# Three 224-column products in the same PSUM columns, in place of one of 448 and one of 224, in the expert units

## The chip, the cores and the metric

The kernel runs on one core of a Trainium2 chip. The metric is the device time of one execution in microseconds (us), and the time of the kernel before is the median of three runs. A profiled execution is one further run, for which the hardware profiler recorded every instruction.

## The reference, cut to what matters

The reference is a transformer of three layers over 256 tokens of width 1024, in float32. The change touches the last stage alone, a layer with 16384 small experts of which each token uses 8 x 16. For the chosen experts of each token the reference computes

```
hid = jnp.einsum('thkd,td->thk', u[ib], xb)
a = jax.nn.gelu(hid.astype(jnp.float32), approximate=False) * gb
out = jnp.einsum('thk,thkd->td', a.astype(x.dtype), v[ib])
```

where `u` and `v` are tables of 16384 rows of 1024 numbers, `ib` the indices of the chosen experts and `gb` their gates.

## The kernel before, in words

For 224 of the 256 tokens (`T = 224`) the kernel computes all 16384 experts, in 128 units of 128 experts: a unit of `u` is a matrix of 1024 x 128 (512 KB), streamed from HBM, and so is a unit of `v`. The gates of experts that were not chosen are zero. The other 32 tokens fetch their rows by index ("picks"), which the change does not touch.

To keep float32 accuracy from products in fp32r, each operand is split into a high part and a low part, and a product is the sum of three: high x high, high x low, low x high. ACT rounds each half of a weight unit from `ring` to `w_hi` (L1493), and POOL (L684), or DVE in the second half of the expert stage (L2820), subtracts to get `w_lo`. The tokens' parts lie beside each other: `h[:, k, 0]` is the high part and `h[:, k, 1]` the low one.

The expert stage has these parts, in this order:

- early units: 72 units of `u` (`peer_early0`, `peer_early1`), while DVE selects the experts of each token. TensorE (PE) runs `feature_apart` (L799), for each of eight blocks k of 128 rows one product of the high weights with both parts of the tokens (L808, 2 x 224 columns) and one of the low weights with the high part (L809, 224 columns). The first fills columns 0 to 447 of a PSUM bank, the second adds to columns 0 to 223. So high x low stands apart in columns 224 to 447. ACT copies that part to SBUF (L1944), DVE adds it (`summed_early`, L2664), ACT applies Gelu (`activated`, L1937) and frees the bank. After unit 67 PE waits for DVE's selection (`chosen`) and transposes it (L754).
- build units: 56 units of `u` (`peer_build`). In the same loop PE scatters the gates of four tokens at a time with one-hot matrices (`scatter`, L1414, 8 records a unit), and DVE makes the one-hots, weighs the activations, adds the halves (`summed_build`, L2792) and works on picks. ACT copies the low half (L1982) and applies Gelu into `stage` (L1963), which goes to HBM and comes back later.
- late units: 128 units of `v`, written to eight banks (`acc6_0` to `acc6_7`) that all 128 units add to. `late_unit` has for each of eight blocks one product of 2 x 224 columns (L1437) and one of 224 (L1439).
- the end: for each of eight banks DVE copies the left half (L2866), waits, and adds the right half (L2868); PE transposes the result back (L1455 to L1463), DVE adds it to the residual (L2875) and SP stores it.

The order on each engine is written out by hand, and semaphores tie the engines together. `w_hi` and `w_lo` hold four halves, so that ACT and POOL can be at most two units ahead of PE. A product's stationary operand is the weight block, and each matmul instruction is preceded by a load of its own (rows of PEld).

In an earlier stage the same three-part product occurs in two other forms, at a width of 256: `passes` (L771, L776) makes three products of 256 columns into the same columns, and `feature_apart` with `n=256` makes one of 512 and one of 256.

## Time and profile before

| what | value |
|---|---|
| median of 3 runs | 1663.44 us (1662.82 to 1664.09) |
| the profiled execution: its own time | 1665.73 us |
| its span in the trace | 1664.0 us |
| PE busy | 1625.5 us, 98% of the span |
| POOL, DVE, ACT busy | 1128.9, 1049.4, 975.2 us |
| granted TensorE clock, mean | 0.994 of full speed |

The span runs from the first to the last recorded instruction. Busy times of PE are modelled at their ends, since products overlap; the start times are the ones to read for pace. PEld are the loads of the stationary operand, which run beside the products.

### The profile page before, as it was taken

To read this page: it belongs to the slowest core of one execution; us is meant where nothing else is said; L and a number is where in the kernel's file an instruction comes from. 1 tells how busy PE (TensorE), PEld (TensorE's weight loads), DVE (VectorE), ACT (ScalarE), POOL (GpSimd) and SP (SyncE) were. 2 spreads that over 40 slices of the span, in tenths; PEclk is the share of its full clock that TensorE was granted. 3 is DMA by queue.
4 is the path that set the end of the run, shared out by engine and by line. 5 is a ranking of instruction groups with operands and counts; after the bars stand their busy time and mean duration, and the time that the engine had idled before them with its cause. 6 is when DMAs were issued, how large, how long until landed. Compare 5 with 4: busy or idle time off the path is not lost.

```text
span 1664.0 us, 30522 instructions
## 1 busy us (share of the span) xinstructions
PE 1625.5 (98%) x10334; PEld 1485.7 (89%) x10334; DVE 1049.4 (63%) x2326; ACT 975.2 (59%) x1962; POOL 1128.9 (68%) x897
## 2 busy tenths in 40 slices
PE   8999999999999999999999999999999999999998
PEld 7888888889998888799998998988999999999997
DVE  2785433334343333755534399996999988889997
ACT  5555665556465555666644667675555566666664
POOL 8445799998989999886645799997899811111120
PEclk9999999999999999999999999999999999999999
DMA  6323455555545555544343465665777788899994
GB/s 233 102 102 114 152 179 188 188 189 167 188 165 190 188 189 189 169 163 138 127 178 101 135 207 192 205 221 192 236 252 252 248 290 287 269 311 313 332 336 157
DMA packets 104318, 334.38 MB, mean 201 GB/s; under 512 B 12144, under 2 KB 26608, under 8 KB 103952
## 3 DMA queue, kind: packets, MB, share of 16 engines
q1 hardware_dynamic: 94368, 294.99, 52.0%
q0 software_dynamic: 9696, 37.91, 7.5%
q8 instruction: 61, 1.00, 0.3%
q14 instruction: 49, 0.40, 0.1%
q10 hardware_dynamic: 144, 0.08, 0.0%
HBM read 324.90 MB, written 7.47 MB: 200 GB/s over the span
## 4 chain that ended last, share of the span: by engine, by line
PE 80%; POOL 9%; issue 4%; DVE 3%; ACT 2%; DMA 1%; SPq 0%; POOLq 0%; DVEq 0%; ACTq 0%
PE bank L776 27%; PE bank L808 16%; PE bank L1437 13%; POOL w_lo L684 8%; PE bank L809 8%; PE bank L1439 6%; PE bank L1414 3%; PE bank L754 1%; PE bank L1326 1%; DMA ring<-stream 1%; ACT w_hi L1493 1%; PE bank L855 1%; PE bank L869 0%; DVE arena L2261 0%; PE bank L1337 0%
## 5 line engine op out<-in xcount | busy, mean ns | idle before, releaser
L684 POOL TENSOR_TENSOR w_lo<-ring,w_hi 128x512 fp32r<-128x512 f32 x804 | 1042.2, 1313 | 243.6 <-ACT w_hi L1493 209.0
L1493 ACT ACTIVATE w_hi<-ring 128x512 fp32r<-128x512 f32 x1060 | 663.2, 630 | 528.2 <-PE bank L809 247.4
L808 PE MATMUL bank<-h_high_and_low,w_hi 128*128 128x448 f32 (+1 forms) x1728 | 583.3, 388 | 4.5 <-POOL w_lo L684 4.5
L809 PE MATMUL bank<-h_high_and_low,w_lo 128*128 128x224 f32 (+1 forms) x1728 | 467.4, 270 | 0.0
L808 PEld LDWEIGHTS bank<-h_high_and_low,w_hi 128*128 128x128 f32 x1728 | 324.9, 188 | 55.1 <-POOL w_lo L684 6.4
L809 PEld LDWEIGHTS bank<-h_high_and_low,w_lo 128*128 128x128 f32 x1728 | 328.7, 190 | 1.6
L1437 PE MATMUL bank<-A_high_and_low,w_hi 128*128 128x448 f32 x1024 | 321.1, 375 | 1.6 <-ACT mask_parts L1963 1.6
L776 PE MATMUL bank<-h_high_and_low,w_hi 128*128 128x256 f32 x1504 | 286.7, 289 | 4.8 <-POOL w_lo L684 4.1
L1439 PE MATMUL bank<-A_high_and_low,w_lo 128*128 128x224 f32 x1024 | 269.3, 263 | 0.0
L776 PEld LDWEIGHTS bank<-h_high_and_low,w_hi 128*128 128x128 f32 x1504 | 241.6, 195 | 8.1 <-issue 3.8
L776 PE MATMUL bank<-h_high_and_low,w_lo 128*128 128x256 f32 x752 | 215.0, 286 | 0.0
L1437 PEld LDWEIGHTS bank<-A_high_and_low,w_hi 128*128 128x128 f32 x1024 | 191.8, 187 | 16.9 <-DVE A_high_and_low L2827 1.8
L1439 PEld LDWEIGHTS bank<-A_high_and_low,w_lo 128*128 128x128 f32 x1024 | 195.1, 190 | 0.0
L2820 DVE TENSOR_TENSOR w_lo<-ring,w_hi 128x512 fp32r<-128x512 f32 x256 | 176.3, 689 | 26.0 <-ACT w_hi L1493 13.9
L696 POOL DMA_INDIRECT arena<-v_rows,rows x32 | 38.5, 1203 | 186.8 <-DVE arena L2760 154.1
L776 PEld LDWEIGHTS bank<-h_high_and_low,w_lo 128*128 128x128 f32 x752 | 146.5, 195 | 1.0 <-issue 0.7
L776 PE MATMUL bank<-w_hi,A_high_and_low 128*128 128x512 f32 x432 | 143.0, 392 | 0.6 <-DVE A_high_and_low L2453 0.3
L2445 DVE TENSOR_TENSOR bank<-bank,arena 128x256 f32<-128x256 f32 x44 | 19.0, 433 | 146.4 <-ACT arena L1769 146.2
L776 PE MATMUL bank<-w_hi,h_high_and_low 128*128 128x512 f32 (+1 forms) x336 | 102.5, 379 | 2.3 <-POOL w_lo L684 2.0
L776 PEld LDWEIGHTS bank<-w_hi,A_high_and_low 128*128 128x128 f32 x432 | 81.2, 188 | 19.7 <-DVE A_high_and_low L2453 1.2
L2002 ACT ACTIVATE A_high_and_low<-arena 128x224 fp32r<-128x224 f32 x127 | 49.7, 391 | 66.0 <-PE bank L1439 64.4
L776 PE MATMUL bank<-w_lo,A_high_and_low 128*128 128x512 f32 x216 | 84.6, 392 | 0.0
(387 smaller groups left out, 1909.7 us busy)
## 6 DMA issues: line engine op xcount, KB each, us to landing
ring<-stream SPq DMA_DIRECT2D x530, 512.0 KB
spill<-mask_parts SPq DMA_DIRECT2D x56, 112.0 KB
XN<-spill SPq DMA_DIRECT2D x56, 112.0 KB, 5.4
arena<-branch_w POOLq DMA_DIRECT2D x1, 3072.0 KB, 12.6
X<-x SPq DMA_DIRECT2D x2, 512.0 KB, 4.6
arena<-kv_w SPq DMA_DIRECT2D x1, 1024.0 KB, 7.6
out<-X SPq DMA_DIRECT2D x4, 256.0 KB, 2.2
arena<-row POOLq DMA_DIRECT2D x1, 512.0 KB, 5.0
```

The lines of the kernel that those rows point to most:

```text
L684: nc.gpsimd.tensor_tensor(w_lo[:, hs, :], ring[:, slot(phase, e), k * HALF:(k + 1) * HALF], w_hi[:, hs, :].bitcast(F32), ALU.subtract) \
L696: nc.gpsimd.indirect_dma_start(fetched[:, s % FETCH, :], None, (u_rows if s < PICKED else v_rows), bass.IndirectOffsetOnAxis(pick_index[:, ...
L776: last = mm(dst, a, b, start=start and n == 0, stop=stop and n == 2, skip_group_check=True)
L808: mm(dst[:, 0:2 * n], high, h[:, k, :, 0:n], start=k == 0, stop=False, skip_group_check=True)
L809: last = mm(dst[:, 0:n], low, h_hi[:, k, 0:n], start=False, stop=k == KC - 1, skip_group_check=True)
L1414: last = mm(bank(name)[:, n * P:(n + 1) * P], OH1[:, j % 2, n, :], OH2[:, j % 2, n, :], start=True, stop=True)
L1437: mm(dst[:, 0:2 * T], high, A2[:, :, n % 2, 0:T], start=n == 0, stop=False, skip_group_check=True)
L1439: last = mm(dst[:, 0:T], low, A_hi[:, n % 2, 0:T], start=False, stop=n == NKEYS - 1, skip_group_check=True)
L1493: A(w_hi[:, half_slot(phase, e, k), :], ring[:, slot(phase, e), k * HALF:(k + 1) * HALF], ACT.Copy).then_inc(rounded, 1)
L2002: A(A_hi[:, nxt % 2, 0:T], chunk(GATED + nxt if nxt < EARLY else nxt - EARLY), ACT.Copy).then_inc(ev("late_high"), 1)
L2445: chain(V.tensor_tensor(gate[:, 0:S], gate[:, 0:S], LOW[:, q % 2, 0, :], ALU.add))
L2820: V.tensor_tensor(w_lo[:, hs, :], ring[:, slot(phase, e), k * HALF:(k + 1) * HALF], w_hi[:, hs, :].bitcast(F32), ALU.subtract) \
```

## The change

`feature_apart` stays for the earlier stages. In the expert stage a new function, `feature_summed`, takes its place, and the late units are written likewise: high x high, high x low and low x high each have a product of 224 columns, and all three add to columns 0 to 223 of the bank. What copied and added the right halves is gone on ACT and DVE, in all three kinds of units and at the end. Gelu reads the bank after the unit's last product.

```diff
+            def feature_summed(dst, phase, e, i=0):
+                for half in range(2):
+                    pe.wait_ge(*half_split(phase, e, i, half))
+                    for c in range(4):
+                        k = 4 * half + c
+                        high, low = weights(phase, e, half, slice(c * P, (c + 1) * P))
+                        mm(dst[:, 0:T], high, h_hi[:, k, 0:T], start=k == 0, stop=False, skip_group_check=True)
+                        mm(dst[:, 0:T], high, h_lo[:, k, 0:T], start=False, stop=False, skip_group_check=True)
+                        last = mm(dst[:, 0:T], low, h_hi[:, k, 0:T], start=False, stop=k == KC - 1,
+                                  skip_group_check=True)
+                    last.then_inc(halves_used, 1)
...
-                            feature_apart(bank(f"early{q}"), phase, q, i, n=T)
+                            feature_summed(bank(f"early{q}"), phase, q, i)
...
-                        feature_apart(bank(f"build{c % 3}"), "peer_build", g, i, n=T)
+                        feature_summed(bank(f"build{c % 3}"), "peer_build", g, i)
...
-                            mm(dst[:, 0:2 * T], high, A2[:, :, n % 2, 0:T], start=n == 0, stop=False,
+                            mm(dst[:, 0:T], high, A_hi[:, n % 2, 0:T], start=n == 0, stop=False,
+                               skip_group_check=True)
+                            mm(dst[:, 0:T], high, A_lo[:, n % 2, 0:T], start=False, stop=False,
                                skip_group_check=True)
...
                 def activated(u):
-                    act.wait_ge(ev("early_sum"), u + 1)
+                    phase, at = ("peer_early0", u) if u < before_last else ("peer_early1", u - before_last)
+                    act.wait_ge(*unit_used(phase, at % 4, at // 4))
                     A(chunk(GATED + u), bank(f"early{u % 4}")[:, 0:T], ACT.Gelu).then_inc(*frees(f"early{u % 4}"))
...
-                    act.wait_ge(*unit_used(phase, at % 4, at // 4))
-                    A(chunk(GATED + u), bank(f"early{u % 4}")[:, T:2 * T], ACT.Copy).then_inc(ev("early_low"), 1)
-                    if u >= 1:
-                        activated(u - 1)
+                    activated(u)
...
-                    act.wait_ge(*unit_used("peer_build", g, i))
-                    A(stage[:, n % STAGED, :], bank(f"build{n % 3}")[:, T:2 * T], ACT.Copy).then_inc(ev("build_low"), 1)
-                    if n:
-                        staged(n - 1)
-                staged(GATED - 1)
+                    staged(n)
...
-                        dve.wait_ge(*unit_used(phase, u % 4, (u - at) // 4))
-                        dve.wait_ge(ev("early_low"), u + 1)
-                        hidden = bank(f"early{u % 4}")[:, 0:T]
-                        V.tensor_tensor(hidden, hidden, chunk(GATED + u), ALU.add).then_inc(ev("early_sum"), 1)
...
-                    summed_build(n - 2)
...
-                    V.tensor_copy(by_feature[:, k, :], b[:, 0:T]).then_inc(ev("features_copied"), 1)
-                    dve.wait_ge(ev("features_copied"), k + 1)
-                    V.tensor_tensor(by_feature[:, k, :], by_feature[:, k, :], b[:, T:2 * T],
-                                    ALU.add).then_inc(*frees(f"acc6_{k}"))
+                    V.tensor_copy(by_feature[:, k, :], b[:, 0:T]).then_inc(*frees(f"acc6_{k}"))
```

## Rows read from the trace of the kernel before

**Rows 1.** The page: busy us (share) of each engine, and the chain's engines.
```profile
PE 1625.5 (98%) x10334; PEld 1485.7 (89%) x10334; DVE 1049.4 (63%) x2326; ACT 975.2 (59%) x1962; POOL 1128.9 (68%) x897
...
PE 80%; POOL 9%; issue 4%; DVE 3%; ACT 2%; DMA 1%; SPq 0%; POOLq 0%; DVEq 0%; ACTq 0%
```

**Rows 2.** A late stretch by windows: us, busy of each engine, PEclk, DMA share, GB/s.
```profile
1400.00:1500.00 100.00, 100.00 (x640) 95.37 (x640) 83.00 (x137) 61.98 (x121) 14.90 (x13) 1.00 0.86 289
```

**Rows 3.** Late units by line and shape, PE and PEld: count, busy us, mean ns.
```profile
L1437 PE MATMUL bank<-A_high_and_low,w_hi 128*128 128x448 f32 x1024 | 321.1, 375 | 1.6 <-ACT mask_parts L1963 1.6
...
L1437 PEld LDWEIGHTS bank<-A_high_and_low,w_hi 128*128 128x128 f32 x1024 | 191.8, 187 | 16.9 <-DVE A_high_and_low L2827 1.8 <-ACT mask_parts L1963 0.3
```

**Rows 4.** PE in order of time, late units: start us, us, instruction.
```profile
1400.13 0.26 PE L1439 MATMUL bank<-A_high_and_low,w_lo 128*128 128x224 f32 x1
1400.23 0.37 PE L1437 MATMUL bank<-A_high_and_low,w_hi 128*128 128x448 f32 x1
...
1404.93 0.38 PE L1437 MATMUL bank<-A_high_and_low,w_hi 128*128 128x448 f32 x1
```

**Rows 5.** PE in order of time, an earlier stage: triples of 256 columns (L776).
```profile
699.84 0.28 PE L776 MATMUL bank<-w_lo,h_high_and_low 128*128 128x256 f32 x1
...
702.71 0.28 PE L776 MATMUL bank<-w_lo,h_high_and_low 128*128 128x256 f32 x1
```

**Rows 6.** PE in order of time, an earlier stage: 512 and 256 columns by turns.
```profile
304.92 0.40 PE L808 MATMUL bank<-h_high_and_low,w_hi 128*128 128x512 f32 x1
...
307.04 0.40 PE L808 MATMUL bank<-h_high_and_low,w_hi 128*128 128x512 f32 x1
```

**Rows 7.** PE in order of time, an earlier stage: 512 columns alone (L776).
```profile
299.70 0.40 PE L776 MATMUL bank<-w_hi,A_high_and_low 128*128 128x512 f32 x1
...
301.52 0.39 PE L776 MATMUL bank<-w_hi,A_high_and_low 128*128 128x512 f32 x1
```

**Rows 8.** PEld in order of time: loads for products of 2 columns (L1213).
```profile
778.30 2.31 PEld L1213 LDWEIGHTS bank<-tri_and_block,arena 128*128 128x128 f32 x20
```

**Rows 9.** PE in order of time: first early unit, transposes, first build unit.
```profile
943.46 0.47 PE L808 MATMUL bank<-h_high_and_low,w_hi 128*128 128x448 f32 x1
...
1125.41 1.79 PE L754 MATMUL bank<-ident,arena 128*128 128x128 f32 x6 [4.68 <-DVE arena L2728]
...
1138.78 0.45 PE L808 MATMUL bank<-h_high_and_low,w_hi 128*128 128x448 f32 x1
```

**Rows 10.** ACT and POOL in order of time, early units: start, us, [idle before <-releaser].
```profile
1014.31 0.36 ACT L1937 ACTIVATE arena<-bank 128x224 f32<-128x224 f32 x1 [3.43 <-DVE bank L2664]
...
1015.26 15.05 POOL L684 TENSOR_TENSOR w_lo<-ring,w_hi 128x512 fp32r<-128x512 f32 x12 [1.77 <-ACT w_hi L1493]
```

**Rows 11.** Windows behind the transposes (columns as in rows 2).
```profile
1126.00:1129.00 3.00, 2.86 (x11) 2.58 (x11) 0.76 (x3) 0.00 (x0) 0.00 (x0) 0.50 0.02 3
```

**Rows 12.** Groups by line, DVE, early units (943 to 1120 us).
```profile
L2664 DVE TENSOR_TENSOR bank<-bank,arena 128x224 f32<-128x224 f32 x66 | 26.4, 400 | 6.4 <-ACT arena L1944 3.8
```

**Rows 13.** PE in order of time: the first late product.
```profile
1331.90 0.44 PE L1437 MATMUL bank<-A_high_and_low,w_hi 128*128 128x448 f32 x1 [1.58 <-ACT mask_parts L1963]
```

**Rows 14.** DVE and PE in order of time: the end.
```profile
1651.10 0.39 DVE L2866 COPY arena<-bank 128x224 f32<-128x224 f32 x1 [1.18 <-PE bank L1439]
1651.53 0.39 DVE L2868 TENSOR_TENSOR arena<-arena,bank 128x224 f32<-128x224 f32 x1
1652.06 0.39 DVE L2866 COPY arena<-bank 128x224 f32<-128x224 f32 x1
...
1658.77 2.48 DVE L2875 TENSOR_TENSOR X<-X,bank 128x512 f32<-128x512 f32 x4
...
1653.09 1.03 PE L1455 MATMUL bank<-arena,iota 128*128 128x512 f32 x2
1653.96 0.27 PE L1460 MATMUL bank<-ident,arena 128*128 128x128 f32 x1
...
1654.29 0.27 PE L1460 MATMUL bank<-ident,arena 128*128 128x128 f32 x1
```

More of the change, by code:

```diff
@@ L1957, in experts @@
                               ACT.Copy).then_inc(*frees(f"sel{t}"))
-                activated(EARLY - 1)
                 def staged(c):
-                    act.wait_ge(ev("build_sum"), c + 1)
+                    i, g = c // BUILD_GROUPS, c % BUILD_GROUPS
+                    act.wait_ge(*unit_used("peer_build", g, i))
                     A(stage[:, c % STAGED, :], bank(f"build{c % 3}")[:, 0:T],
@@ L2659, in summed_early @@
                     for u in range(len(emitted), min(len(emitted) + n, EARLY)):
-                        phase, at = ("peer_early0", 0) if u < EARLY - 4 else ("peer_early1", EARLY - 4)
-                        dve.wait_ge(*unit_used(phase, u % 4, (u - at) // 4))
-                        dve.wait_ge(ev("early_low"), u + 1)
-                        hidden = bank(f"early{u % 4}")[:, 0:T]
-                        V.tensor_tensor(hidden, hidden, chunk(GATED + u), ALU.add).then_inc(ev("early_sum"), 1)
                         emitted.append(u)
@@ L2784, in weigh @@
                                     ALU.mult).then_inc(*frees(name))
-                def summed_build(n):
-                    i, g = n // BUILD_GROUPS, n % BUILD_GROUPS
-                    dve.wait_ge(*unit_used("peer_build", g, i))
-                    dve.wait_ge(ev("build_low"), n + 1)
-                    hidden = bank(f"build{n % 3}")[:, 0:T]
-                    V.tensor_tensor(hidden, hidden, stage[:, n % STAGED, :], ALU.add).then_inc(ev("build_sum"), 1)
                 one_hots(0)
@@ L2809, in experts @@
                 weigh(GROUPS_OF_4 - 2)
-                summed_build(GROUPS_OF_4 - 2)
                 weigh(GROUPS_OF_4 - 1)
@@ L2840, in experts @@
                 low(0)
-                summed_build(GROUPS_OF_4 - 1)
                 split_unit("peer_late", 1)
```

## The prediction

> **What bounds the kernel now.** I read the page first: PE is busy 98% of the span and makes 80% of the chain that ended last, POOL 9%, DVE 3%, ACT 2% [rows 1]. The reader should see in this that what ACT and DVE lose in this change is off the path nearly everywhere, and that the price of the products themselves decides. Then the windows, for a late stretch: PE has no idle time, and its weight loads are at work 95% of it, so there is little room for more loads [rows 2]. Then the groups, for the counts: as many loads as products, 1024 each [rows 3]; every product brings a load, also where the block is that of the product before. Then PE in order of time, because busy times are modelled and start times are not: from 1400.23 to 1404.93 us lie 15 pairs (448 and 224 columns), 313.3 ns a pair [rows 4].
>
> **What a product of 224 costs alone.** No row has three of them in a run, so I bound the time of a triple from the nearest rows, all at the granted clock of 2.4 GHz.
> - Columns. 512-column products alone start every 227.5 ns (1.82 us for 8) [rows 7]; at 2.4 GHz 512 columns are 213.3 ns, so 14 ns come on top. Triples of 256 take 358.8 ns (2.87 us for 8), 119.6 a product [rows 5], 13 ns over their columns. So a product costs its columns plus about 13.5 ns. These triples use one stationary block twice running, as the new units will, and show no discount for it. For 224 columns this gives 93.3 + 13.5 = 106.8, a triple 320.
> - Loads. Products of two columns can be limited only by their loads: 20 loads in 2.31 us, the last of 0.19 [rows 3, 8], start every 111.5 ns. A triple that is held to this pace takes 335.
> - The rest of the pair. At 13.5 over its columns the product of 448 takes 200.2, which leaves 113.1 of the 313.3 [rows 4] for that of 224. That is more than its columns explain and near the pace of loads. A triple by this: 339.
> - An earlier stage has both forms: 512 and 256 by turns take 353.3 (2.12 us for 6) [rows 6], three of 256 take 358.8 [rows 5]. Splitting costs 5.5 ns there, where a product is still longer than a load.
>
> I take 336 for the triple, since the load row and the rest of the pair agree within 2 ns, and the narrow product is the first in this kernel whose columns take less than a load. Ends: 320 and 339; far ends, below, 300 and 359.
>
> A load's time also has a rule: the Trainium skill, TensorE: Matmul & The Clock Gate, section LDWEIGHTS (loading the stationary operand), says that it is the number of columns over 1.2 GHz, which is 107 ns for 128. The load row has 111.5. By the rule a triple would be an estimated 320, and the sum below near +1 us in place of +32.
>
> **The change part by part.**
> Late units: 128 x 8 triples at 336 for pairs at 313.3, 22.7 ns each: +23.2 us. Nothing else is on the path there: PE is 100% busy, DVE 83%, ACT 62% [rows 2], and all gain time as PE slows.
>
> Build units: 56 x 8 triples, likewise +10.2. The four scatters a unit stay. POOL and DVE get 0.18 us more a unit. The adds and copies of halves that go were beside PE's work, so they give nothing.
>
> Early units: the stretch from the first early product (943.46) to the first build product (1138.78) takes 195.3 us now [rows 9]. Its 72 units at the pair's pace would be 72 x 8 x 0.3133 = 180.5. The other 14.8 us are: the transposes behind unit 67 (1.79 with the tail of the last [rows 9]) and the first scatter, together some 2.2 by my estimate; the wait of 4.68 for DVE's selection [rows 9]; the clock, granted at 0.50 for 3 us after that wait [rows 11], which stretches the next unit by about 1.1; a wait of about 1.5 behind POOL, which had waited 1.77 for ACT, which had waited 3.43 for DVE's add [rows 10]; and 5.3 of small waits, for POOL has no room: 12 halves in 15.05 us are 1.254 each, 2.51 a unit, the pace of PE itself [rows 10].
> After the change ACT no longer waits for DVE, so the 1.5 go. DVE loses 66 adds of 0.40, 26.4 us [rows 12], and PE comes 12 us later to the selection (68 units x 0.18), so the 4.68 go, with the clock's 1.1. A unit at 8 x 336 = 2.69 gives POOL 0.18 of slack, so of the 5.3 I keep 1 (ends 0 and 5). What is late next is PE alone. New stretch: 72 x 2.688 + 2.2 + 1 = 196.7, +1.4 us (ends 0.4 and 5.4). If the triple were 320, a unit would be 2.56, only just over POOL's 2.51; keeping 2 of the small waits, 188.5, so -6.8.
>
> From build to late: PE waits 1.58 for the last banks [rows 13]. A copy, an add and a hand-over go from the chain that frees the last two: -0.5 (ends 0 and -1.2). The wait at the start of the build, for POOL's first fetches, I leave as it is, less 0.3 that a slower PE hides.
>
> The end: a bank takes DVE 0.43 for the copy and 0.53 for the add and the way to the next (1651.10, 1651.53, 1652.06) [rows 14]. Without the second step eight banks take 8 x 0.53 = 4.2 from the first in place of 7.7, and PE becomes the later one: from 1653.09 two leading products of 0.87 and eight steps of 0.33 [rows 14], 4.4 us, to about 1657.6. The first two of the four last adds (2.48 for four) fit ahead of this, two remain: about 1658.9 in place of 1661.3, -2.4.
>
> Sum: 23.2 + 10.2 + 1.4 - 0.8 - 2.4 = +31.6 us. The profiled execution's own time is 1665.73, 2.3 above the median of 1663.44; I add the sum to the median: 1695.
>
> With 339 the sum is 26.3 + 11.5 + 3.1 - 3.2 = +38, 1701; with 320 it is 6.9 + 3.0 - 6.8 - 3.2 = -0.1, 1663.
>
> **The rivals.**
> No change: loads keep up with 224 columns, and the triple costs its columns and 13.5 a product, 320. Then PE loses 10 us in the late and build units and gets as much back from the waits of the early units and the end: 1663. For it: after a 224 product the next starts 100 ns later [rows 4], so a load need not always take 111. Against: the following one then starts later by more than its columns, and the sum of the pair is what counts. Chance 0.10. Values of 321 to 330, where loads partly hide (up to 1683), get 0.14.
>
> Faster: the pace that decides is the 100 ns between the start of a 224 product and the next [rows 4], a start that waits neither for a load nor for the second of two equal blocks. At exactly 100 the triple is 300, and late and build units give 13.6 + 6.0 back; the early units fall to POOL's 2.51, so 180.5 + 2.2 + 2 = 184.7, -10.6; with 3.2 that is -33: 1630. It decides from a triple under 318. Against: [rows 5, 6] show no split that is free. Where the triple only equals the pair, 313, it is -0.1 - 10.6 - 3.2: 1650. Chance for all of this 0.11.
> The Trainium skill, TensorE: Matmul & The Clock Gate, section Back-to-back issue gap, has a rule of this kind: a gap of N over 2.4 GHz plus 2.5 ns, which makes 285 for the pair and 287.5 for the triple, and the splitting nearly free: an estimated 1653 with early units at POOL's pace. The trace has 313.3 for that pair [rows 4], so its rows don't bear the rule out.
>
> Much slower: 119.6 is not columns plus 13 but a floor that any product with a fresh load has, so that 224 columns cost as much as 256. Then a triple is 359: late +46.8, build +20.5, early 72 x 2.872 + 3.2 = 210.0, +14.7; less 3.2, +79: 1742. Against: 113 is left for the narrow product in the pair. Chance 0.07.
>
> That the change doesn't do what it says could only show in the number of products: 3 x 8 instead of 2 x 8 in each of 256 units, 2048 more.
>
> **How the numbers follow.** The forecast (331 to 342 for the triple) has 0.58. Its own range is 1684 to 1708. Left out of the range are the faster case (0.11) and the floor (0.07), 0.18; so the range runs from just under the case of no change, 1662, to 1708. About 0.2% is what a measurement of this kernel can tell from no change, 3.3 us. Faster by more: 0.13, the faster case and a little of that of 320. Same: 0.08. Slower: 0.79, all the rest.
>
> **What would show it right or wrong.** In PE's order of time of a late unit, the time of eight triples: 2.69 us by the forecast, 2.56 where columns decide, 2.51 or less in the faster case, 2.87 with the floor. In PEld, loads that start every 111 to 112 ns with no pause. In the early units, ACT's wait for the adds and PE's wait for the selection are gone, POOL waits for ACT between halves, and the clock holds. At the end, PE and not DVE sets the pace of the eight steps. The prediction is wrong if late units are under 2.6 us, or if a new wait of more than 3 us appears in the early units.

## The result and the profile after

The changed kernel takes 1692.82 us (median of 4 runs, 1691.8 to 1693.75); the kernel before, run beside it, 1663.55 (4 runs, 1662.82 to 1664.09). The ratio is 1.0171, 95% interval [1.0159, 1.0184]: slower by 1.7%, 2.2 us under the forecast of 1695. Two of the four runs of the kernel narrow_corrections below (2003 us, at a mean granted clock of 0.834) are not compared with the other runs, which all lie at 0.988 or more.

The spans are 1664.0 and 1692.0 us, 28.0 apart. Cut at the start of the first product of each stage, as in [rows 9, 13, 14], they divide like this:

| stage | before | after | difference | forecast |
|---|---|---|---|---|
| ahead of the early units | 943.46 | 945.15 | +1.7 | 0 |
| early units | 195.3 | 194.5 | -0.8 | +1.4 |
| build units | 193.1 | 201.0 | +7.9 | +9.4 |
| late units | 321.2 | 343.1 | +22.0 | +23.2 |
| end | 10.9 | 8.2 | -2.7 | -2.4 |

(The forecast's 10.2 and its -0.8 for the junctions both fall in the row of the build units, since the wait ahead of the first late product does.)

The page of the kernel after, the engines' busy times and the engines of the chain that ended last, to be read against [rows 1]:

```profile
PE 1666.5 (98%) x12382; PEld 1561.6 (92%) x12382; DVE 1025.7 (61%) x2190; ACT 950.8 (56%) x1834; POOL 1139.0 (67%) x897
...
PE 93%; DVE 2%; ACT 2%; POOL 1%; issue 1%; DMA 0%; SPq 0%; DVEq 0%; ACTq 0%; POOLq 0%
```

PE has 2048 more products, 3 x 8 in place of 2 x 8 in 256 units, and ACT and DVE have 128 and 136 instructions fewer, so the change does what it says. PE's share of the chain went from 80% to 93% while its busy share stayed at 98%: the stretches in which the chain used to run through POOL (9%, now 1%) are gone, and PE's own pace took their place.

Windows of the kernel after: an earlier stage, the stretch behind the transposes, and a late stretch (columns as in [rows 2]):

```profile
80.00:110.00 30.00, 25.88 (x151) 23.77 (x150) 22.37 (x48) 12.65 (x31) 10.20 (x8) 0.77 0.22 73
1126.00:1129.00 3.00, 3.00 (x29) 3.00 (x29) 0.00 (x0) 1.51 (x3) 3.00 (x4) 1.00 0.70 266
1400.00:1500.00 100.00, 100.00 (x898) 100.00 (x897) 77.85 (x131) 58.16 (x114) 14.19 (x13) 1.00 0.80 266
```

The last line answers to [rows 2]: loads are at work 100% of the stretch where they had 95%, and 897 loads in 100 us are one every 111.5 ns. The second answers to [rows 11]: the clock holds at 1.00 where it fell to 0.50. The first has no place in the change; it is taken up below.

PE and PEld in order of time in a late unit of the kernel after (start us, us, instruction), which answer to [rows 4, 8]. PE first, then its loads:

```profile
1419.85 0.27 PE L1450 MATMUL bank<-A_high_and_low,w_hi 128*128 128x224 f32 x1
...
1425.88 0.27 PE L1450 MATMUL bank<-A_high_and_low,w_hi 128*128 128x224 f32 x1
```

```profile
1419.86 0.19 PEld L1452 LDWEIGHTS bank<-A_high_and_low,w_hi 128*128 128x128 f32 x1
...
1421.98 0.19 PEld L1454 LDWEIGHTS bank<-A_high_and_low,w_lo 128*128 128x128 f32 x1
```

From 1419.85 to 1425.88 lie 18 triples (L1450, L1452 and L1454 by turns): 335 ns each, eight in 2.68 us. The loads from 1419.86 to 1421.98 are 19 spacings of 111.6 ns. Products and loads go at one pace. A product's line lasts 0.27 or 0.28 us and a load's 0.19, at a spacing of 0.11: the lines overlap, so the pace is read from the starts and not from the lengths.

PE in order of time at the cuts between the stages, the kernel after (in brackets the idle time before an instruction and what ended it):

```profile
945.15 0.37 PE L820 MATMUL bank<-h_high_and_low,w_hi 128*128 128x224 f32 x1
...
1127.48 0.82 PE L754 MATMUL bank<-ident,arena 128*128 128x128 f32 x6
1128.06 0.35 PE L820 MATMUL bank<-h_high_and_low,w_hi 128*128 128x224 f32 x1
...
1139.67 0.35 PE L820 MATMUL bank<-h_high_and_low,w_hi 128*128 128x224 f32 x1
...
1340.69 0.37 PE L1450 MATMUL bank<-A_high_and_low,w_hi 128*128 128x224 f32 x1 [1.42 <-DVE A_high_and_low L2821]
```

The transposes no longer wait for the selection: no bracket, where [rows 9] has 4.68 us. The wait ahead of the first late product has only shrunk from 1.58 [rows 13] to 1.42, and another engine ends it now.

The waits between 943 and 1122 us, the kernel after (total us, times, longest):

```profile
ACT w_hi L1508 <- PE bank L822: 70.4, 121, 0.9
POOL w_lo L684 <- ACT w_hi L1508: 8.8, 6, 5.4
```

No line for PE is in that answer at all, and none for ACT behind an add of DVE. ACT waits for PE to free a buffer, 121 times, and POOL for ACT: PE sets the pace of both.

### The profile page after: what moved, and what is told of

Its sections match the earlier page's. It is cut to its first block, busy times and chain, and to the rows that moved or that the text cites. A ratio compares the mean times of both kernels' runs of the same rounds, so it can differ in the third digit from the quotient of the medians.

```text
span 1692.0 us, 34244 instructions
## 1 busy us (share of the span) xinstructions
PE 1666.5 (98%) x12382; PEld 1561.6 (92%) x12382; DVE 1025.7 (61%) x2190; ACT 950.8 (56%) x1834; POOL 1139.0 (67%) x897
## 4 chain that ended last, share of the span: by engine, by line
PE 93%; DVE 2%; ACT 2%; POOL 1%; issue 1%; DMA 0%; SPq 0%; DVEq 0%; ACTq 0%; POOLq 0%
PE bank L776 27%; PE bank L808 10%; PE bank L1450 7%; PE bank L822 7%; PE bank L1452 7%; PE bank L820 7%; PE bank L821 7%; PE bank L1454 7%; PE bank L809 5%; PE bank L1427 3%; POOL w_lo L684 1%; PE bank L754 1%; PE bank L1339 1%; PE bank L868 1%; PE bank L882 0%
## 5 line engine op out<-in xcount | busy, mean ns | idle before, releaser
L684 POOL TENSOR_TENSOR w_lo<-ring,w_hi 128x512 fp32r<-128x512 f32 x804 | 1061.5, 1333 | 239.8 <-ACT w_hi L1508 201.2
L776 PE MATMUL bank<-h_high_and_low,w_hi 128*128 128x256 f32 x1504 | 288.7, 290 | 4.5 <-POOL w_lo L684 3.8
L820 PE MATMUL bank<-h_high_and_low,w_hi 128*128 128x224 f32 x1024 | 285.3, 279 | 0.0
L1450 PE MATMUL bank<-A_high_and_low,w_hi 128*128 128x224 f32 x1024 | 281.0, 274 | 1.4 <-DVE A_high_and_low L2821 1.4
L821 PE MATMUL bank<-h_high_and_low,w_hi 128*128 128x224 f32 x1024 | 280.9, 274 | 0.0
L822 PE MATMUL bank<-h_high_and_low,w_lo 128*128 128x224 f32 x1024 | 280.9, 274 | 0.0
L1452 PE MATMUL bank<-A_high_and_low,w_hi 128*128 128x224 f32 x1024 | 280.9, 274 | 0.0
L1454 PE MATMUL bank<-A_high_and_low,w_lo 128*128 128x224 f32 x1024 | 280.9, 274 | 0.0
L776 PEld LDWEIGHTS bank<-h_high_and_low,w_hi 128*128 128x128 f32 x1504 | 243.3, 196 | 8.0 <-issue 3.8
L808 PE MATMUL bank<-h_high_and_low,w_hi 128*128 128x512 f32 x704 | 250.5, 398 | 0.0
L776 PE MATMUL bank<-h_high_and_low,w_lo 128*128 128x256 f32 x752 | 215.8, 287 | 0.0
L1450 PEld LDWEIGHTS bank<-A_high_and_low,w_hi 128*128 128x128 f32 x1024 | 196.6, 192 | 1.6 <-DVE A_high_and_low L2821 1.6
L809 PE MATMUL bank<-h_high_and_low,w_lo 128*128 128x256 f32 x704 | 197.5, 281 | 0.0
L820 PEld LDWEIGHTS bank<-h_high_and_low,w_hi 128*128 128x128 f32 x1024 | 196.6, 192 | 0.2
L822 PEld LDWEIGHTS bank<-h_high_and_low,w_lo 128*128 128x128 f32 x1024 | 196.6, 192 | 0.0
L1454 PEld LDWEIGHTS bank<-A_high_and_low,w_lo 128*128 128x128 f32 x1024 | 196.6, 192 | 0.0
L1452 PEld LDWEIGHTS bank<-A_high_and_low,w_hi 128*128 128x128 f32 x1024 | 196.6, 192 | 0.0
L821 PEld LDWEIGHTS bank<-h_high_and_low,w_hi 128*128 128x128 f32 x1024 | 196.6, 192 | 0.0
L808 PEld LDWEIGHTS bank<-h_high_and_low,w_hi 128*128 128x128 f32 x704 | 132.2, 188 | 32.5 <-issue 0.3
```

The source lines that it names most:

```text
L684: nc.gpsimd.tensor_tensor(w_lo[:, hs, :], ring[:, slot(phase, e), k * HALF:(k + 1) * HALF], w_hi[:, hs, :].bitcast(F32), ALU.subtract) \
L776: last = mm(dst, a, b, start=start and n == 0, stop=stop and n == 2, skip_group_check=True)
L808: mm(dst[:, 0:2 * n], high, h[:, k, :, 0:n], start=k == 0, stop=False, skip_group_check=True)
L809: last = mm(dst[:, 0:n], low, h_hi[:, k, 0:n], start=False, stop=k == KC - 1, skip_group_check=True)
L820: mm(dst[:, 0:T], high, h_hi[:, k, 0:T], start=k == 0, stop=False, skip_group_check=True)
L821: mm(dst[:, 0:T], high, h_lo[:, k, 0:T], start=False, stop=False, skip_group_check=True)
```

## The experiments

The kernel before was run again beside these kernels: 1666.47 us (median of 7) beside the first four, 1664.34 (17) beside the next four, 1665.52 (15) beside the last two. Each ratio is to the runs beside the kernel.

**1. split_only.** The kernel before, with its product of 448 cut into two of 224 in the two column ranges, in all units. The adds and copies stay.

```diff
-                            mm(dst[:, 0:2 * T], high, A2[:, :, n % 2, 0:T], start=n == 0, stop=False,
+                            mm(dst[:, 0:T], high, A_hi[:, n % 2, 0:T], start=n == 0, stop=False,
+                               skip_group_check=True)
+                            mm(dst[:, T:2 * T], high, A_lo[:, n % 2, 0:T], start=False, stop=False,
                                skip_group_check=True)
```

> The kernel before with its 448-column product as two of 224 into the two halves of the bank; all copies and adds of halves stay. Theory (three loads bound the triple, whatever columns they write): the triple takes 334 ns as in the changed kernel, late units 2.67 us, and DVE's end stays as before: about 1695 us. Rival (adding three times running to the same columns is what costs): in two column ranges the triple falls towards 313 and the time to about 1665. ACT's wait for DVE's add in the early units stays here, PE's wait for the selection goes, since PE comes later.

Measured: 1703.9 us (1701.69 to 1705.91), ratio 1.0225 [1.0208, 1.0242]. PE in order of time, the transposes and a late unit of split_only:

```profile
1130.84 0.55 PE L754 MATMUL bank<-ident,arena 128*128 128x128 f32 x3 [3.03 <-DVE arena L2743]
...
1449.20 0.28 PE L1450 MATMUL bank<-A_high_and_low,w_hi 128*128 128x224 f32 x1
...
1452.55 0.27 PE L1450 MATMUL bank<-A_high_and_low,w_hi 128*128 128x224 f32 x1
```

Ten triples from 1449.20 to 1452.55 are 335 ns each, as in the changed kernel. So the price does not come from adding all three products into the same columns; it comes from there being three. The total is 9 us above what was expected. Some 3 of these lie in the kernel before, which took 1666.47 us beside this kernel and 1663.44 when the expectation was formed; most of the rest lies in the early units, and the first line shows a part of it: PE still waits 3.03 us for the selection, although it comes to it later. The waits of DVE say why (943 to 1122 us of split_only):

```profile
DVE bank L2679 <- ACT arena L1959: 11.1, 19, 3.0
```

Each add stands in DVE's order among the selection's instructions, and needs ACT's copy, which needs the unit's products. A slower PE delays the adds and so the selection: DVE waits 11.1 us where it had waited 3.8 [rows 12]. The early stretch becomes 200.0 us (945.31 to 1145.27). ACT's wait for DVE's adds, which was expected to stay, fell from 5.9 us to 0.8: of the two waits the other one was left.

**2. adds_gone_only.** The other half of the change: the pairs of the kernel before, without the adds and copies. High x low is still computed, in columns 224 to 447, but left out of the sum.

```diff
-                            feature_summed(bank(f"early{q}"), phase, q, i)
+                            feature_apart(bank(f"early{q}"), phase, q, i, n=T)
```

(against the changed kernel, and likewise in build and late units)

> The changed kernel with the products of the kernel before (448 and 224); nothing copies or adds the right halves, so the products of the high weights with the tokens' low parts are left out of the result. Theory: the copies and adds were beside PE's work except in the early units and at the end; late and build units keep 313.3 ns a pair, the early stretch falls by 7 to 11 us to POOL's pace, the end by 2.5: about 1652 us. Rival (ACT and DVE were not in the way at all): 1661; rival (they held PE up more widely): below 1645.

Measured: 1652.53 us (1651.56 to 1653.73), ratio 0.992 [0.9903, 0.9936]. PE in order of time, the cuts of adds_gone_only:

```profile
942.04 0.47 PE L808 MATMUL bank<-h_high_and_low,w_hi 128*128 128x448 f32 x1
...
1114.91 0.82 PE L754 MATMUL bank<-ident,arena 128*128 128x128 f32 x6
...
1127.33 0.45 PE L808 MATMUL bank<-h_high_and_low,w_hi 128*128 128x448 f32 x1
```

The wait for the selection is gone and the early stretch is 185.3 us, 10.0 less. The build units (193.2) and the late units (321.2) did not move, the end went from 10.9 to 8.1. So the adds cost 13 us in all, at the two places where they are on the path, and nothing in 56 build units, where they ran beside PE. Stage by stage the two halves stand like this (us against the kernel before):

| stage | split only | adds gone only | both: the change |
|---|---|---|---|
| early units | +4.6 | -10.0 | -0.8 |
| build units | +9.7 | +0.1 | +7.9 |
| late units | +22.2 | 0.0 | +22.0 |
| end | -0.2 | -2.8 | -2.7 |

Late units and the end add up. The early units do not: with triples, taking away the adds is worth 200.0 - 194.5 = 5.5 us and no longer 10, since part of the waits was already covered by the slower PE. Nor do the build units: each half by itself keeps a wait of PE behind POOL there (1.5 us in split_only, 1.7 in adds_gone_only, 1.56 before), which the changed kernel doesn't have.

**3. other_order.** The changed kernel with the products in the order high x high, low x high, high x low, so that no product uses the block of the one before it.

```diff
-                            mm(dst[:, 0:T], high, A_lo[:, n % 2, 0:T], start=False, stop=False,
+                            mm(dst[:, 0:T], low, A_hi[:, n % 2, 0:T], start=False, stop=False,
                                skip_group_check=True)
-                            last = mm(dst[:, 0:T], low, A_hi[:, n % 2, 0:T], start=False, stop=n == NKEYS - 1,
+                            last = mm(dst[:, 0:T], high, A_lo[:, n % 2, 0:T], start=False, stop=n == NKEYS - 1,
                                       skip_group_check=True)
```

> The changed kernel with the products of a triple in the order high x high, low x high, high x low, so that no block is loaded twice running within a triple. Theory (each product has a load of its own, and a repeated block gives no discount): same time, 1692 to 1694. Rival (a repeated block is loaded faster or skipped in part): slower, by 10 us or more; rival (the repeat costs): faster by as much.

Measured: 1691.97 us (1690.91 to 1693.92), ratio 1.0157 [1.014, 1.0174], the same as the change. Repeating a block brings neither a discount nor a penalty: it is loaded again.

**4. narrow_corrections.** The changed kernel, with the two corrections of the late units cut to 160 columns. For 64 of the 224 tokens the corrections of these units are left out.

```diff
-                            mm(dst[:, 0:T], high, A_lo[:, n % 2, 0:T], start=False, stop=False,
+                            mm(dst[:, 0:160], high, A_lo[:, n % 2, 0:160], start=False, stop=False,
                                skip_group_check=True)
```

(likewise for low x high)

> The changed kernel with the second and third product of every late triple over 160 columns in place of 224; the two corrections are left out for the other 64 tokens. Theory (loads bound): late triple still 334 ns, time 1692 to 1694. Rival (a product takes its columns and about 18 ns): the triple falls by 2 x 27 = 53 ns, the time by 55 us to about 1638.

Measured: 1692.71 and 1693.8 us in the two runs that are compared. PE in order of time, then its loads, a late unit of narrow_corrections:

```profile
1449.71 0.31 PE L1450 MATMUL bank<-A_high_and_low,w_hi 128*128 128x224 f32 x1
1449.85 0.24 PE L1452 MATMUL bank<-A_high_and_low,w_hi 128*128 128x160 f32 x1
1449.93 0.28 PE L1454 MATMUL bank<-A_high_and_low,w_lo 128*128 128x160 f32 x1
...
1452.39 0.31 PE L1450 MATMUL bank<-A_high_and_low,w_hi 128*128 128x224 f32 x1
```

```profile
1449.64 0.19 PEld L1450 LDWEIGHTS bank<-A_high_and_low,w_hi 128*128 128x128 f32 x1
...
1452.32 0.19 PEld L1450 LDWEIGHTS bank<-A_high_and_low,w_hi 128*128 128x128 f32 x1
```

Eight triples in 2.68 us are 335 ns, as before the cut. A triple with 128 columns less, which are 53 ns at 2.4 GHz, costs the same: what is paid for is three loads, not columns. The starts of the products are uneven now (0.14, 0.08 and 0.12 us apart), while the 24 spacings of the loads from 1449.64 to 1452.32 are 111.7 ns each: the even pace is that of the loads. This settles the question on which the forecast and its rival of no change differed.

**5. low_in_two.** The kernel before, with low x high of the late units as two products of 112: no column more, one load more.

```diff
-                            last = mm(dst[:, 0:T], low, A_hi[:, n % 2, 0:T], start=False, stop=n == NKEYS - 1,
-                                      skip_group_check=True)
+                            mm(dst[:, 0:T // 2], low, A_hi[:, n % 2, 0:T // 2], start=False, stop=False,
+                               skip_group_check=True)
+                            last = mm(dst[:, T // 2:T], low, A_hi[:, n % 2, T // 2:T], start=False,
+                                      stop=n == NKEYS - 1, skip_group_check=True)
```

> The kernel before with the late units' product of the low weights as two of 112 columns into the two parts of the same left half; everything else as before. Theory (a load every 111.5 ns is the least): the group of 448 + 112 + 112 takes 200 + 2 x 111.5 = 423 ns in place of 313, +112 us, about 1776. Rival (a product takes its columns and 13.5 ns): 200 + 2 x 60 = 320, +7 us, about 1671.

Measured: 1779.93 us (two runs, 1777.64 and 1782.22), ratio 1.0689 [1.067, 1.0708]. PE in order of time, a late unit of low_in_two:

```profile
1449.65 0.43 PE L1437 MATMUL bank<-A_high_and_low,w_hi 128*128 128x448 f32 x1
1449.92 0.21 PE L1439 MATMUL bank<-A_high_and_low,w_lo 128*128 128x112 f32 x1
1449.97 0.28 PE L1441 MATMUL bank<-A_high_and_low,w_lo 128*128 128x112 f32 x1
...
1451.79 0.42 PE L1437 MATMUL bank<-A_high_and_low,w_hi 128*128 128x448 f32 x1
```

Five groups in 2.14 us are 428 ns each, 115 more than the pair's 313.3 [rows 4], for 1024 groups. One more product with its load, and not a column more, costs about a load. The second narrow product starts 50 ns after the first, and what follows it 110 to 120 ns later: single spacings vary, and only the sum of a group can be read as a price. The 50 ns also tell loads from products: two products can start closer than 111 ns, so that pace is no least distance between products. No run has products without loads of their own.

**6. late_as_before.** The changed kernel, with pairs and adds in the late units and at the end.

```diff
-                            mm(dst[:, 0:T], high, A_hi[:, n % 2, 0:T], start=n == 0, stop=False,
-                               skip_group_check=True)
-                            mm(dst[:, 0:T], high, A_lo[:, n % 2, 0:T], start=False, stop=False,
+                            mm(dst[:, 0:2 * T], high, A2[:, :, n % 2, 0:T], start=n == 0, stop=False,
                                skip_group_check=True)
```

> The changed kernel with late units and end as in the kernel before. Theory (the stages' prices add up): 1692.8 - 22.0 for the late units + 2.7 for the end = 1673.5. Rival (early and build units were slowed by something that late units cause, or the other way round): off by more than 3 us.

Measured: 1671.97 us (1670.94 to 1673.95), ratio 1.0041 [1.0026, 1.0055], within 1.6 us of what was expected. The early stretch is 194.5 us again: the terms of the late units stand by themselves.

**7. idle_adds.** The changed kernel, with an add of 128 x 224 on DVE that nobody waits for, in the place of each add removed from the early units ahead of unit 68.

```diff
+                chain(V.memset(CW, 0.0))
...
                     for u in range(len(emitted), min(len(emitted) + n, EARLY)):
+                        if u < EARLY - 4:
+                            chain(V.tensor_tensor(CW[:, 0:T], CW[:, 0:T], iota128[:, 0:1].broadcast_to([P, T]), ALU.add))
                         emitted.append(u)
```

> The changed kernel with 68 adds of 224 columns given back to DVE where the adds of halves stood, on scratch, without their waits for PE and ACT. If it was DVE's load that made PE wait for the selection, some 20 us more of DVE work would bring it back near the edge: PE reaches the transposes 21.9 us after the point where DVE was done, so at most 1 us of wait, 1693. If it was the coupling (DVE waiting for PE's units, which the run with the product split showed), no wait at all: 1693. Against both: a wait of 3 to 5 us as in the run with the product split, 1697.

Measured: 1716.72 us (1714.76 to 1719.11), ratio 1.0308 [1.0293, 1.0323], far from what was expected. The groups of DVE (943 to 1150 us) and the waits (943 to 1180 us) of idle_adds:

```profile
L2671 DVE TENSOR_TENSOR arena<-arena,iota 128x224 f32<-128x224 f32 x68 | 38.9, 573 | 2.3
```

```profile
ACT arena L1963 <- DVE arena L2701: 17.9, 1, 17.9
PE bank L820 <- POOL w_lo L684: 17.8, 2, 17.1
...
```

An idle add, with both inputs in SBUF, took 573 ns where the real one, with an input in PSUM, had taken 400 [rows 12], so the load was heavier than the one it stood for: 38.9 us. And the room for it was smaller than expected: in the changed kernel DVE is done 16.6 us ahead of the transposes and not 21.9, as the part on the prediction shows. The cost came at a place that had not been thought of: ACT stands 17.9 us at its instruction for the first token tile's differences (after unit 32), with the roundings of the weights behind it in its order, and PE starves behind POOL. So the run does not measure the adds' load as meant. It shows that load alone, without any wait for PE, can make DVE late, and that its selection work is due in the early units not only after unit 67 but already after unit 32.

**8 to 10. Triples only where an add is on the path.** If a triple costs 21.7 ns more than a pair and the adds cost only at two places, a mixture should beat both kernels. All three keep pairs in build and late units, and at the end ACT copies the right half of each bank to SBUF, so that DVE has one instruction a bank. They differ in the early units: one_in_four has triples without adds in every fourth unit, last_eight in units 60 to 67, two_eights in units 24 to 31 and 60 to 67. The edit of two_eights, cut:

```diff
+SUMMED = {64, 65, 66, 67, 60, 63, 61, 62, 24, 25, 26, 27, 28, 29, 30, 31}
...
+                            if summed:
+                                feature_summed(bank(f"early{q}"), phase, q, i)
+                            else:
+                                feature_apart(bank(f"early{q}"), phase, q, i, n=T)
...
+                for k in range(KC):
+                    act.wait_ge(ev("features_summed"), k + 1)
+                    A(by_feature[:, k, :], bank(f"acc6_{k}")[:, T:2 * T], ACT.Copy).then_inc(ev("features_copied"), 1)
...
-                    V.tensor_copy(by_feature[:, k, :], b[:, 0:T]).then_inc(ev("features_copied"), 1)
                     dve.wait_ge(ev("features_copied"), k + 1)
-                    V.tensor_tensor(by_feature[:, k, :], by_feature[:, k, :], b[:, T:2 * T],
+                    V.tensor_tensor(by_feature[:, k, :], by_feature[:, k, :], b[:, 0:T],
```

> A version meant to beat both: pairs of 448 and 224 everywhere but in every fourth early unit, which has the triple and no add; at the end ACT copies the right half while DVE adds the left. Theory: early 54 x 2.507 + 18 x 2.676 = 183.5, + 2.2 + some 4 of waits, without the wait for the selection: -5; the end -2.5: about 1656 to 1658. Rival (DVE stays late, since it waits for the other adds): the selection wait stays, 1663.

Measured: 1663.4 us (1660.55 to 1665.03), ratio 0.9989 [0.998, 0.9997]: the rival's value. PE at the transposes, and one group of DVE (943 to 1110 us), of one_in_four:

```profile
1122.96 0.55 PE L754 MATMUL bank<-ident,arena 128*128 128x128 f32 x3 [3.46 <-DVE arena L2752]
1123.84 0.74 PE L754 MATMUL bank<-ident,arena 128*128 128x128 f32 x3 [0.34 <-DVE arena L2752]
```

```profile
L2706 DVE TENSOR_TENSOR arena<-arena 128x256 f32<-128x256 f32 x16 | 14.1, 882 | 0.1
```

The wait for the selection is still 3.8 us, of 4.68, though 17 adds of 0.4 ahead of it are gone. Part of what DVE gained it lost at once: its 16 adds of 128 x 256 took 882 ns each, and 603 before, 4.5 us of the 6.8.

> Pairs of 448 and 224 everywhere but in early units 60 to 67, the last eight ahead of PE's wait for the selection, which have the triple and no add; the end as in the run with one in four. Theory (the adds of the last units stand ahead of the selection's last steps in DVE's order, so PE must wait for them whatever its pace): without these eight adds the selection is 2 to 3 us earlier and PE 1.3 later, the wait of 4.7 falls under 1.5 and the clock holds: -3 to -5, with the end's -2.5 about 1656 to 1658. Rival (DVE's load as a whole makes it late): wait as before, 1662.

Measured: 1662.67 us (1658.98 to 1665.01), ratio 0.9983 [0.9973, 0.9994]. PE in order of time, the transposes, and the waits (943 to 1140 us), of last_eight:

```profile
1123.13 0.55 PE L763 MATMUL bank<-ident,arena 128*128 128x128 f32 x3 [1.46 <-DVE arena L2763]
1124.41 0.55 PE L763 MATMUL bank<-ident,arena 128*128 128x128 f32 x3 [0.73 <-DVE arena L2763]
```

```profile
ACT w_hi L1518 <- DMA ring<-stream: 7.0, 2, 3.7
```

Eight adds taken away just ahead of the selection brought the wait from 4.68 to 2.19 us. But ACT now waits 7.0 us for the weight stream, where the kernel before has 2.7, and little of the gain arrives: the early stretch is 194.2 us, 1.1 less than before, the end 2.5 less. The time is the rival's, but the wait is not as before; the theory had put it under 1.5.

> As last_eight, and early units 24 to 31 too have the triple and no add, the place where ACT waited 3.4 us for DVE's add. Theory: that wait goes (about 1.5 us on PE) for 1.3 us of longer units; the selection comes 2 us earlier at most: 1655 to 1658. Rival (units without adds only shift DVE's waits): no gain over last_eight, or 1 us slower.

Measured: 1659.64 us (1658.36 to 1661.22), ratio 0.9963 [0.9949, 0.9977] against 1665.52: 5.9 us faster than the kernel before; only adds_gone_only, which leaves a part out, took less. PE in order of time, the cuts, of two_eights:

```profile
1122.11 0.55 PE L763 MATMUL bank<-ident,arena 128*128 128x128 f32 x3 [0.47 <-DVE arena L2763]
1123.39 0.55 PE L763 MATMUL bank<-ident,arena 128*128 128x128 f32 x3 [0.74 <-DVE arena L2763]
...
1135.45 0.44 PE L817 MATMUL bank<-h_high_and_low,w_hi 128*128 128x448 f32 x1 [0.60 <-POOL w_lo L693]
```

The early stretch (from 944.34) is 191.1 us, 4.2 less than before, and the end is 8.4, 2.5 less. It is 3.0 us faster than last_eight, where the rival had no gain, and stays 1.6 us short of the expected 1655 to 1658; waits of 1.21 for the selection and 0.60 behind POOL are left.

## Why the prediction was right

**The price of a triple** was the step on which all hung, and it held: 335 ns for a forecast of 336. It came from the row of loads for products of two columns [rows 8], whose 111.5 ns a load is the pace found in the late units of the kernel after. Three readings of before had been set beside each other (320 by columns, 335 by loads, 339 by the rest of the pair), and narrow_corrections and low_in_two show that the middle one names the cause: 128 columns less change nothing, one load more costs 115 ns. The loads' 95% of [rows 2], from which little room for more loads was read, was no measure of that: at 111.5 ns the 640 loads of that stretch need 71 of its 100 us. The sum did not rest on it. Of the rivals, the one of no change (320) falls with narrow_corrections, the faster one (a start 100 ns after a narrow product) with split_only and low_in_two, and the floor at 119.6 for any fresh load with the 335 itself.

**Late and build units.** 128 x 8 x 21.7 ns, from 335.0 less 313.3, are 22.2; the late units grew by 22.0. In the build units 56 x 8 x 21.7 are 9.7, and 7.9 came. Most of the gap is a wait that PE had in the kernel before, behind POOL at the third scatter, and lost. PE in order of time, the kernel before:

```profile
1147.38 0.44 PE L808 MATMUL bank<-h_high_and_low,w_hi 128*128 128x448 f32 x1 [1.56 <-POOL w_lo L684]
```

Between 1139 and 1340 us the kernel after has no wait of PE but the one ahead of the first late product. The prediction had taken 0.3 of this wait away, and all of it went.

**The junction to the late units** was put at -0.5 and gave -0.16. The chain by way of ACT's last Gelu did get shorter, but DVE's first low part of the activations (L2821) ends the wait now, which is only 0.16 us shorter: what is late next there had not been named.

**The early units** were put at +1.4 and came to -0.8. Triples for 72 units are 72 x 8 x 0.335 = 193.0 us, and 194.5 were measured, which leaves 1.5 for the transposes (0.58, from 1127.48 to 1128.06) and the first scatter. So the small waits are gone altogether, where 1 of the 5.3 us had been kept, and transposes with scatter take 1.5 and not 2.2. The mechanism was right (ACT's wait for the adds, the wait for the selection and the clock's fall behind it all went), but one reading under it was not: "PE comes 12 us later to the selection, so the 4.68 go". split_only has the same slower PE and keeps 3.03 us of the wait. It is the adds that make the selection late, by their own time in DVE's order and by the waits that they bring into it; what each of the two is worth the runs do not separate (in idle_adds it is time alone, in split_only the waits grow). After the change DVE is done at 1110.84 us, 16.6 ahead of the transposes at 1127.48, and its next instruction waits until ACT has taken these up, as DVE in order of time shows:

```profile
1132.76 0.30 DVE L2743 COPY bank<-iota 128x128 f32<-128x128 f32 x1 [21.92 <-ACT selT L1968]
```

The reading "POOL has no room" [rows 10] held. Groups of POOL, 943 to 1110 us, the kernel before and the kernel after, and POOL in order of time in adds_gone_only:

```profile
L684 POOL TENSOR_TENSOR w_lo<-ring,w_hi 128x512 fp32r<-128x512 f32 x125 | 159.8, 1318 | 10.1 <-ACT w_hi L1493 10.0
```

```profile
L684 POOL TENSOR_TENSOR w_lo<-ring,w_hi 128x512 fp32r<-128x512 f32 x121 | 156.7, 1316 | 11.9 <-ACT w_hi L1508 8.8
```

```profile
998.93 114.55 POOL L684 TENSOR_TENSOR w_lo<-ring,w_hi 128x512 fp32r<-128x512 f32 x90
```

A half takes 1318 ns before and 1316 after, although PE's unit went from 2.506 us to 2.68: that is POOL's own time, and what PE releases does not stretch it. In the kernel after POOL has room: from 998.47 to 1030.53 us it is busy 31.00 of 32.06, with waits of some 0.1 us for ACT. In adds_gone_only, at the pairs' pace, it is never idle over 90 halves: 1.273 us each, 2.546 a unit, just over PE's 2.506. By this 72 units and the same 1.5 us for transposes and scatter are 184.8, and 185.3 were measured. So without adds POOL sets the pace of pairs, and PE that of triples.

**The end** was put at -2.4 and gave -2.7, and by the steps named. DVE and then PE in order of time, the kernel after:

```profile
1681.68 4.15 DVE L2859 COPY arena<-bank 128x224 f32<-128x224 f32 x8 [1.37 <-PE bank L1454]
...
1688.16 1.29 DVE L2865 TENSOR_TENSOR X<-X,bank 128x512 f32<-128x512 f32 x2 [0.89 <-PE bank L1475]
...
1683.83 1.03 PE L1470 MATMUL bank<-arena,iota 128*128 128x512 f32 x2
```

Eight copies of 0.52 us begin while PE is still at its last products, and the last two adds to the residual wait for PE (0.89): PE sets the pace there, and two adds are left after it.

**Ahead of the early units** 1.7 us were lost that no step of the prediction has. The windows point to the clock, in code that the change does not touch: from 80 to 110 us the granted clock was 0.77 in the kernel after (above) and in the kernel before

```profile
80.00:110.00 30.00, 24.52 (x161) 22.37 (x160) 23.99 (x52) 14.36 (x33) 10.55 (x9) 0.89 0.22 76
```

0.89. PE's 500th product starts at 77.00 us before and 76.78 after, its 700th at 111.83 and 113.55, and the difference of 1.7 stays from there on. The first early product starts anywhere between 940.86 (low_in_two) and 945.31 (split_only) over the kernels of this study, whose code up to there does the same. It is a spread of single runs and no cost of the change; without it the span would have grown by 26.3 us. The sum of 31.6 was therefore too high by some 5: 2.2 in the early units, 1.5 in the build units, 1.2 in the late ones, 0.3 at the end. That the time came within 2.2 us of the forecast is thus in part luck: this spread, which nobody forecast, hid 1.7 us of the 5. What makes the clock differ there from run to run stays open.

## What to carry to other kernels

- In a stream of fp32r products with a load each, a product costs the larger of its columns and the load: by the rows of this case the larger of columns at 2.4 GHz plus 13.5 ns, and 111.5 ns, which meet at some 235 columns (an estimate). The sums of the groups measured here lie within 7 ns of this. Below that width count loads, not columns: one wide product over two operands side by side is cheaper than two narrow ones, also when the second result has to be added by another engine that has time.
- Adds on an idle engine cost only where they stand in front of something due; take them away there alone (16 of 72 early units and the end gave 5.9 us), and look in the order of the engine, not at its busy share, for what that is.
- A merged row of instructions hides short waits between them, so it cannot show by itself that an engine is full: compare the busy time in the window with its length (POOL: 15.05 of 15.05 us in [rows 10], 31.00 of 32.06 after the change), and the length of one instruction at two paces of its neighbour.

## What the runs showed of the hardware that had not been expected

The same DVE instruction, an add of 128 x 256 with both inputs in SBUF, took very different times in kernels that differ only in what runs around it. Groups of DVE, 943 to 1110 us (count, busy us, mean ns), the kernel before and then adds_gone_only:

```profile
L2682 DVE TENSOR_TENSOR arena<-arena 128x256 f32<-128x256 f32 x16 | 9.7, 603 | 0.0
```

```profile
L2684 DVE TENSOR_TENSOR arena<-arena 128x256 f32<-128x256 f32 x16 | 23.2, 1448 | 0.6
```

603 and 1448 ns; the kernel after has 886 and one_in_four 882. What decides is how far POOL is in the half on which it works when the add begins. One add of the kernel before and one of adds_gone_only, each behind the half of POOL that runs at its start (start us, us):

```profile
1053.73 1.29 POOL L684 TENSOR_TENSOR w_lo<-ring,w_hi 128x512 fp32r<-128x512 f32 x1
...
1054.81 0.49 DVE L2682 TENSOR_TENSOR arena<-arena 128x256 f32<-128x256 f32 x1
```

```profile
1053.60 1.28 POOL L684 TENSOR_TENSOR w_lo<-ring,w_hi 128x512 fp32r<-128x512 f32 x1
...
1053.71 1.47 DVE L2684 TENSOR_TENSOR arena<-arena 128x256 f32<-128x256 f32 x1
```

The first add begins 1.08 us into the half, the second 0.11 us into it, and both end some 0.3 us after the half has ended. So do all 32 adds of this group in the two kernels: each ends 0.28 or 0.29 us after the end of a half of POOL. The add waits until POOL is through with its instruction. POOL pays too: its half behind either add takes 1.47 us in place of 1.29.

MAX8, which has one input, has a group of 295 ns in these four kernels, and the adds with an input in PSUM have 400 wherever they occur. The Trainium skill, GPSIMD Engine Reference, section 1 (Specifications), says that GpSimd shares its SBUF interfaces with VectorE, and that instructions of VectorE in a 2-port perf mode or with two SBUF inputs contend with it. The rows agree for two inputs. Some instructions with one SBUF input vary as well (the cast of 128 x 256 takes 1378 ns before and 279 in split_only); in which mode they ran no row shows. Why an add of adds_gone_only meets POOL nearly always at the start of a half stays open. In this kernel these waits take back part of what DVE gains from an add less, as one_in_four showed.
